# Gathering whole rows into half the partitions, and turning them with eight transpositions

## The chip, the cores and the metric

One core of a Trainium2 chip runs the kernel. The metric is device time in microseconds (us) of one execution; lower is better. TensorE does the matrix products, VectorE (DVE) and ScalarE (ACT) the elementwise work, GpSimd (POOL) issues the DMAs whose addresses come from data, and SyncE (SP) issues the others. All DMAs of the core, whichever engine issues them, are carried out by its 16 DMA engines.

## The reference

One inference step of a one-layer encoder over 512 new frames and 64 sample frames: 576 tokens of 1024 channels, float32. After norms, an input projection and two token mixers comes the part that matters here, a mixture of experts:

```python
hf = h.reshape(ntok, d)                              # ntok 576, d 1024
experts, weights = hier_route(hf, ...)               # 2 of 32 experts for each token
gate = xb @ w_gate[e]                                # xb: the tokens of expert e
up = xb @ w_up[e]
yb = (jax.nn.silu(gate) * up) @ w_down[e]            # hidden width 512
out = jnp.einsum('nkd,nk->nd', y, weights)           # h + out is returned
```

Each expert has three float32 matrices of 2 MB (1024x512, 1024x512, 512x1024), so the 32 experts have 201 MB of weights, and each token's row of h is needed twice, once for each of its two experts.

## The kernel before

**Stages.** Up to about 365 us the kernel does the projections, pooling and attention. Until about 445 us it adds the mixer's output to h, writes h to a scratch array in DRAM as half rows (`hn_dram`, two rows of 512 channels for each token, 2 KB each), and routes the tokens. The rest, about half of the span, is the loop over the 32 experts.

**One expert is one block of 64 slots.** A table (`idx`) made from the routing says, for each slot and block, which rows of `hn_dram` belong there. 1152 of the 2048 slots hold a token; the index of an empty slot lies past the end of the array, and its row is not moved. Extra blocks, for experts with more than 64 tokens, exist in code under a branch on their number.

**The steps of block e on TensorE**, in this order: `wide` (the gate and up products, line 1632; block 0 has its own form at line 1652), `turn_x` for block e+1 (line 1615), `turn_hidden` for block e (line 1664), `down` (line 1679). `wide` waits for the gate and up matrices, `down` for the down matrix and for the hidden rows. In between, ScalarE takes the gate product through silu (line 1139), VectorE multiplies it with the up product into `hid` (line 2112); after `turn_x` VectorE copies the turned rows with a gain into `xT` (line 2055), after `turn_hidden` it copies `hidT` (line 2117); after `down` ScalarE scales the output rows into `yb` (line 1143).

**Gather and scatter.** POOL issues, for each block, one indirect DMA that brings its rows into `xg` (line 840) and one that adds its output rows to `y` in DRAM (line 847). The gather of block e+2 is issued when `turn_x` of block e is done, so two blocks' rows are kept, in `xg[:, 0, :]` and `xg[:, 1, :]`: partitions 0 to 63 hold the left half rows of the 64 tokens, partitions 64 to 127 the right half rows. `turn_x` turns each 64x64 piece by a matrix product with an identity, 16 products in a block, the two halves in two corners of the array. The profile shows two MATMUL and two LDWEIGHTS records for each float32 product, so 32 for a block.

**Weights.** SP issues the weight loads in order of use, each into one of 11 places of 2 MB, as soon as the product that used the place before is done. The last three experts' matrices come in parts (the gate and up matrices of block 31 in four, its down matrix in two), and the products of those blocks wait for each part by itself.

**Start of the loop.** When the table is ready (`table_out`, set by the VectorE instruction at line 2082), POOL issues the first two gathers. SP issues the gate load of block 3 when the first gather has landed, and the up load of block 4 when `down` of block 0 is done. `turn_x` of block 0 waits for the first gather and for the table of shares (line 2096).

Of the kernel before, what the change touches and what calls it, by code (L numbers as in the profile page):

```python
# [8 lines left out]
I32 = mybir.dt.int32  # L9
U32 = mybir.dt.uint32  # L10
ALU = mybir.AluOpType
# [3 lines left out]
P = 128  # L15
BANK = 512
D = 1024
KD = D // P
# [10 lines left out]
TOK = SEQ + SAMP  # L29
ALL = TOK + META  # L30
HALF_D = D // 2
UW = META + SEQ + POOL_STATE + SAMP
GROUPS, PER_GROUP, EXPERTS = 4, 8, 32
# [3 lines left out]
SLOTS = 64  # L37
J = -(-TOK // SLOTS)
EXTRA = TOK * TOP // SLOTS
NBLK = EXPERTS + EXTRA  # L40
# [89 lines left out]
def build(nc, x_prompt, x_sample, cache_k, cache_v, state_pool, meta, norm_mix, w_in, q_norm, k_norm, pool_mix,  # L130
          pool_scale, w_pool_out, w_sb_out, w_o, norm_ffn, w_rg, b_rg, w_re, b_re, w_gate, w_up, w_down,
          y_out, nk_prompt, nv_prompt, np_prompt, nk_sample, nv_sample, np_sample, hn_dram):
    with ExitStack() as ctx:
# [7 lines left out]
        place = [base]  # L141

        def sb(name, shape, dt=F32):
            n = 4 if dt != BF16 else 2
            for s in shape[1:]:
                n *= s
            off = place[0]
            place[0] += (n + 31) // 32 * 32
            return nc.alloc_sbuf_tensor_at(name, shape, dt, offset=off)
# [12 lines left out]
        ident = sb("ident", [P, P])  # L162
# [130 lines left out]
        hidT = sb("hidT", [P, KF, SLOTS])  # L293
        hT = nc.alloc_sbuf_tensor_at("hT", [P, 2, KD // 2, P], F32, offset=place[0])
        yb = sb("yb", [P, 2, HALF_D])
        xg = sb("xg", [P, 2, HALF_D])
        xT = sb("xT", [P, 2, KD, SLOTS])
        square2 = nc.alloc_sbuf_tensor_at("square2", [P, HALF_D], BF16, offset=place[0])
        silu = sb("silu", [P, F // 2])
# [9 lines left out]
        small = sb("small", [P, 6, TILES])  # L309
        share = sb("share", [P, TILES, TOP])  # L310
        roots = sb("roots", [P, 6, TILES])
        assert place[0] <= u_off and u_off + 4 * SLOT <= region, (place[0], u_off, region)
        assert top <= 229344, top
        ps = ctx.enter_context(nc.psum_tensor("ps", [P, 8, BANK], F32))
# [2 lines left out]
        def banks(b, lo, hi, rows=P, first=0):  # L317

            return psf[first:first + rows, b * BANK + lo:b * BANK + hi]
# [392 lines left out]
        def _(pool):  # L712
# [103 lines left out]
            pool.tensor_tensor(router[:, :, :], router[:, :, :],  # L816
                               gain_e[:, :].unsqueeze(2).to_broadcast([P, KD, GROUPS + EXPERTS]), ALU.mult).then_inc(router_scaled, 1)
            pool.wait_ge(g_made, 2 * COLS)
            pool.memset(xg[:, :, :], 0.0).then_inc(xg_init, 1)
            y_rows = y_out.rearrange("(t h) n -> t h n", h=2)  # L820
            for t in range(TILES):
                n = TOK_ROWS[t]
# [3 lines left out]
                pool.wait_ge(h_moved[t], 48)  # L826
            pool.wait_ge(h_stored, 16 * TILES)
            pool.wait_ge(xg_init, 1)
            pool.wait_ge(table_out, 1)

            last_row = pool.to_reg(2 * TOK - 1)

            def reached(semaphore, value):

                pool.wait_ge(semaphore, value)
                pool.sem_inc(pool_passed, 1)

            def gather(rows, odd, done):

                pool.indirect_dma_start(out=xg[:, odd, :], out_offset=None, in_=hn_dram,  # L840
                                        in_offset=bass.IndirectOffsetOnAxis(ap=rows.bitcast(U32), axis=0),
                                        bounds_check=last_row, oob_is_err=False).then_inc(done, 16)

            def scatter(e, rows, odd, done):

# [5 lines left out]
            def block_rows(e):  # L851
                return idx[:, e:e + 1]

            gather(block_rows(0), 0, gathered[0])
            gather(block_rows(1), 1, gathered[1])

            def around(e, odd, fetch=True, first=False):

                if fetch:
                    reached(eT_made, e + 1)  # L860
                    gather(block_rows(e + 2), odd, gathered[odd])
                if not first:
                    reached(scattered[odd], (e - odd) * 8)
                if e == 1:
                    pool.wait_ge(y_stored, 16 * TILES)
                if e > 0:
                    scatter(e - 1, block_rows(e - 1), 1 - odd, scattered[1 - odd])
# [11 lines left out]
            with pool.If(n_extra > 0):  # L879
                pool.wait_ge(scattered[1], 16 * (EXPERTS // 2))  # L880
                pool.wait_ge(extra_out, 1)
                with pool.Fori(0, EXTRA) as i:
                    with pool.If(i < n_extra):
                        pool.tensor_copy(in_rows[:, :], idx[:, bass.ds(i + EXPERTS, 1)])
                        pool.tensor_copy(out_wgt[:, 0:1], wgt[:, 0, bass.ds(i + EXPERTS, 1)])
                        pool.tensor_copy(out_wgt[:, 1:2], wgt[:, 1, bass.ds(i + EXPERTS, 1)]).then_inc(extra_rows, 1)
                        reached(extra_rows, i + 1)
                        gather(in_rows[:, :], 0, extra_gathered)
                        scatter(i + EXPERTS, in_rows[:, :], 0, extra_scattered)
                        reached(extra_scattered, i * 16 + 16)  # L890

# [271 lines left out]
        def _(pe):  # L1163
# [445 lines left out]

            def turn_x(odd):  # L1610

                for c in range(KD):
                    for s in range(2):
                        rows = slice(s * SLOTS, (s + 1) * SLOTS)
                        last = pe.matmul(banks(odd, c * SLOTS, (c + 1) * SLOTS, SLOTS, s * SLOTS),  # L1615
                                         xg[rows, odd, :].rearrange("p (f c) -> p c f", c=KD)[:, c, :], ident[rows, rows],
                                         start=True, stop=True, skip_group_check=True)
                last.then_inc(eT_made, 1)

            def wide(e, odd, gate, up, parts=0):  # L1620
# [70 lines left out]
            for e in range(EXPERTS):  # L1691
                odd = e % 2
# [40 lines left out]
        def _(dve):  # L1733
            count = [0]

            def link(ins):

                count[0] += 1
                ins.then_inc(step, 1)
                dve.wait_ge(step, count[0])  # L1740
# [323 lines left out]
            for t in (0, 1):  # L2064
# [14 lines left out]
            choose(2)  # L2079
            slots(2)  # L2080
            dve.wait_ge(rows_tabled, 3)
            dve.tensor_scalar(idx[:, 0:EXPERTS], banks(6, 0, EXPERTS), -1.0, unused[:, :], ALU.mult,
                              ALU.add).then_inc(table_out, 1)
            dve.wait_ge(route_e, 3)
# [41 lines left out]
            with dve.If(n_extra > 0):  # L2126
                kt = TOP * TILES
                dve.wait_ge(down_made, EXPERTS)
                link(dve.tensor_tensor(x_prod[:, :, :], hot[:, :, :, :].rearrange("p t k e -> p (t k) e"),
                                       ebase[:, 0, :].unsqueeze(1).to_broadcast([P, kt, EXPERTS]), ALU.mult))  # L2130
                link(dve.tensor_reduce(x_base[:, :], x_prod[:, :, :], AX.X, ALU.add))
                over = [P, kt, J - 1]
                dve.tensor_scalar(x_past[:, :], rank[:, :], float(SLOTS), None, ALU.is_ge)
                link(dve.tensor_tensor(x_steps[:, :, :], rank[:, :].unsqueeze(2).to_broadcast(over),
                                       iota_j[:, :].unsqueeze(1).to_broadcast(over), ALU.is_ge))
                link(dve.tensor_reduce(x_blk[:, :], x_steps[:, :, :], AX.X, ALU.add))
                link(dve.scalar_tensor_tensor(out=rank[:, :], in0=x_blk[:, :], scalar=-float(SLOTS), in1=rank[:, :],
                                              op0=ALU.mult, op1=ALU.add))
                link(dve.tensor_tensor(x_blk[:, :], x_blk[:, :], x_base[:, :], ALU.add))
                link(dve.tensor_tensor(x_blk[:, :], x_blk[:, :], x_past[:, :], ALU.mult))  # L2140
                link(dve.tensor_scalar(x_blk[:, :], x_blk[:, :], -1.0, None, ALU.add))
                dve.tensor_tensor(x_hot[:, :, :], iota_r[:, :].unsqueeze(1).to_broadcast([P, kt, 2 * SLOTS]),
                                  rank[:, :].unsqueeze(2).to_broadcast([P, kt, 2 * SLOTS]), ALU.is_equal)
                link(dve.tensor_tensor(x_blk_hot[:, :, :], iota_e[:, 0:EXTRA].unsqueeze(1).to_broadcast([P, kt, EXTRA]),
                                       x_blk[:, :].unsqueeze(2).to_broadcast([P, kt, EXTRA]), ALU.is_equal))
                for t in range(TILES):
                    b = x_blk_hot[:, 2 * t:2 * t + 2, :]
                    dve.tensor_scalar(x_val[:, 2 * t:2 * t + 2, 0, :], b, token[:, t:t + 1], None, ALU.mult)
                    dve.tensor_tensor(x_val[:, 2 * t:2 * t + 2, 1, :], b,
                                      share[:, t, :].unsqueeze(2).to_broadcast([P, TOP, EXTRA]), ALU.mult)  # L2150
                    last = dve.tensor_scalar(x_val[:, 2 * t:2 * t + 2, 2, :], b, roots[:, 4, t:t + 1], None, ALU.mult)
                last.then_inc(extra_in, 1)
                dve.wait_ge(extra_tabled, 1)
                dve.tensor_scalar(idx[:, EXPERTS:], banks(1, 0, EXTRA), -1.0, unused[:, :], ALU.mult, ALU.add)
                link(dve.tensor_copy(wgt[:, :, EXPERTS:],
                                     banks(1, EXTRA, 3 * EXTRA).rearrange("p (v b) -> p v b", v=2)))
                dve.sem_inc(extra_out, 1)
                with dve.Fori(0, EXTRA) as i:
                    with dve.If(i < n_extra):
                        take_x(i + EXPERTS, 0)  # L2160
                        dve.wait_ge(extra_rows, i + 1)
                        take_up(i + EXPERTS, 0, out_wgt[:, 1:2])
                        take_hidden(i + EXPERTS, 0)
# [38 lines left out]
```

## Time and profile before

| | |
|---|---|
| median of 3 runs | 939.94 us (938.84 to 940.37) |
| the profiled execution's own time | 940.99 us |
| its span, first to last instruction | 939.2 us |
| mean granted TensorE clock | 0.972 of full speed |
| busy share of the span | PE 93%, PE weight loads 63%, DVE 29%, ACT 23%, POOL 13% |

The span lies 1.8 us inside the execution's own time, and that execution took 1.05 us more than the median. Times in the trace are counted from the span's start. PE is TensorE's matrix products, PEld its weight loads.

### The profile page before, as it was taken

To read this page: it belongs to the slowest core of one execution; us is meant where nothing else is said; L and a number is where in the kernel's file an instruction comes from. 1 tells how busy PE (TensorE), PEld (TensorE's weight loads), DVE (VectorE), ACT (ScalarE), POOL (GpSimd) and SP (SyncE) were. 2 spreads that over 40 slices of the span, in tenths; PEclk is the share of its full clock that TensorE was granted. 3 is DMA by queue.
4 is the path that set the end of the run, shared out by engine and by line. 5 is a ranking of instruction groups with operands and counts; after the bars stand their busy time and mean duration, and the time that the engine had idled before them with its cause. 6 is when DMAs were issued, how large, how long until landed. Compare 5 with 4: busy or idle time off the path is not lost.

```text
span 939.2 us, 13698 instructions
## 1 busy us (share of the span) xinstructions
PE 872.5 (93%) x5940; PEld 590.7 (63%) x5940; DVE 272.4 (29%) x526; ACT 212.8 (23%) x398; POOL 124.9 (13%) x136
## 2 busy tenths in 40 slices
PE   4999998999999999997899999999999999888994
PEld 3787886788889998785645455454454554444451
DVE  5654355446464455107301011010110110101010
ACT  4422336345444333124000000000000000000000
POOL 6010034000000000000111112111211211111101
PEclk9999999999999999997799999999999999999997
DMA  9242203121213444995889999999999999999992
GB/s 278 73 142 90 68 13 121 35 68 35 68 34 102 147 136 163 364 347 189 351 345 415 419 418 414 421 409 416 415 415 418 418 418 415 415 417 414 415 400 69
DMA packets 61293, 251.49 MB, mean 268 GB/s; under 512 B 8081, under 2 KB 32705, under 8 KB 48560
## 3 DMA queue, kind: packets, MB, share of 16 engines
q1 hardware_dynamic: 50752, 234.83, 62.7%
q0 software_dynamic: 9440, 15.76, 6.3%
q8 instruction: 48, 0.79, 0.3%
q10 hardware_dynamic: 1040, 0.00, 0.1%
q14 instruction: 13, 0.11, 0.0%
HBM read 242.30 MB, written 15.59 MB: 275 GB/s over the span
## 4 chain that ended last, share of the span: by engine, by line
PE 89%; DVE 5%; issue 3%; ACT 1%; DMA 1%; POOLq 0%; SPq 0%; DVEq 0%; ACTq 0%
PE ps L1632 23%; PE ps L1226 16%; PE ps L1679 14%; PE ps L1615 7%; PE ps L1193 4%; PE ps L1194 4%; PE ps L1195 4%; PE ps L1664 3%; PE ps L1218 3%; PE ps L1323 2%; PE ps L1582 1%; PE ps L1395 1%; PE ps L1571 1%; PE ps L1372 1%; PE ps L1652 1%
## 5 line engine op out<-in xcount | busy, mean ns | idle before, releaser
L1632 PE MATMUL ps<-whole,xT 128*64 128x512 f32 x992 | 219.1, 592 | 7.5 <-issue 7.5
L1632 PEld LDWEIGHTS ps<-whole,xT 128*64 128x64 f32 x992 | 84.5, 137 | 136.7 <-issue 136.7
L1679 PE MATMUL ps<-whole,hidT 128*64 128x512 f32 x512 | 127.0, 640 | 18.4 <-issue 17.3
L2112 DVE SCALAR_TENSOR_TENSOR hid<-ps,wgt,silu 128x256 f32<-128x256 f32 x32 | 15.5, 484 | 371.1 <-ACT silu L1139 371.1
L1679 PEld LDWEIGHTS ps<-whole,hidT 128*64 128x64 f32 x512 | 42.8, 146 | 78.9 <-issue 78.2
L1615 PEld LDWEIGHTS ps<-ident,xg 64*64 64x64 f32 x1024 | 63.9, 212 | 25.3 <-issue 24.7
L1226 PE MATMUL ps<-hn_hi,gate_high 128*128 128x288 f32 x256 | 77.4, 302 | 0.3 <-ACT mixedT L1026 0.3
L847 POOL DMA_INDIRECT out_y_dram<-yb,idx x32 | 50.5, 1577 | 191.6 <-ACT yb L1143 166.3
L1226 PE MATMUL ps<-hn_lo,gate_high 128*128 128x288 f32 x256 | 75.6, 295 | 0.0
L1226 PE MATMUL ps<-hn_hi,gate_low 128*128 128x288 f32 x256 | 75.3, 294 | 0.0
L1143 ACT ACTIVATE yb<-ps,wgt 128x512 f32<-128x512 f32 x32 | 22.0, 687 | 227.3 <-PE ps L1679 227.3
L1615 PE MATMUL ps<-ident,xg 64*64 64x64 f32 x1024 | 68.4, 284 | 0.4 <-DVE wgt L2096 0.4
L840 POOL DMA_INDIRECT xg<-hn_dram,idx x32 | 33.5, 1047 | 220.6 <-PE ps L1615 199.3
L1139 ACT ACTIVATE silu<-ps,wgt 128x256 f32<-128x256 f32 x32 | 15.1, 473 | 198.2 <-PE ps L1632 198.2
L1193 PE MATMUL ps<-ring_r,hn_hi 128*128 128x512 f32 (+1 forms) x120 | 48.6, 405 | 4.7 <-DVE hn_lo L1768 4.7
L1226 PEld LDWEIGHTS ps<-hn_hi,gate_high 128*128 128x128 f32 x256 | 48.1, 188 | 0.6 <-issue 0.4
L1226 PEld LDWEIGHTS ps<-hn_lo,gate_high 128*128 128x128 f32 x256 | 48.1, 188 | 0.1
L1226 PEld LDWEIGHTS ps<-hn_hi,gate_low 128*128 128x128 f32 x256 | 48.2, 188 | 0.0
L1194 PE MATMUL ps<-ring_r,hn_hi 128*128 128x512 f32 (+1 forms) x120 | 47.8, 398 | 0.0
L1195 PE MATMUL ps<-ring_r,hn_lo 128*128 128x512 f32 (+1 forms) x120 | 47.6, 397 | 0.0
L1858 DVE TENSOR_TENSOR_SCAN keep<-keep,zeros 128x144 f32<-128x144 f32 (+4 forms) x36 | 35.0, 972 | 36.5 <-ACT keep L992 36.4
L1664 PE MATMUL ps<-ident,hid 64*64 64x64 f32 x512 | 36.0, 280 | 1.5 <-DVE hid L2112 1.5
(279 smaller groups left out, 1173.9 us busy)
## 6 DMA issues: line engine op xcount, KB each, us to landing
whole<-in_w_down_dram SPq DMA_DIRECT2D x31, 2048.0 KB, 27.8
whole<-in_w_gate_dram SPq DMA_DIRECT2D x29, 2048.0 KB, 27.2
whole<-in_w_up_dram SPq DMA_DIRECT2D x29, 2048.0 KB, 26.2
gate_raw<-in_w_in_dram SPq DMA_DIRECT2D x16, 512.0 KB, 4.3
ring<-in_w_in_dram SPq DMA_DIRECT2D x3, 2048.0 KB, 8.5
ring<-in_w_o_dram SPq DMA_DIRECT2D x2, 2048.0 KB, 8.0
whole<-in_w_gate_dram SPq DMA_DIRECT2D x4, 1024.0 KB, 42.7
whole<-in_w_up_dram SPq DMA_DIRECT2D x4, 1024.0 KB, 40.6
```

What stands on the lines that cost most here:

```text
L840: pool.indirect_dma_start(out=xg[:, odd, :], out_offset=None, in_=hn_dram, in_offset=bass.IndirectOffsetOnAxis(ap=rows.bitcast(U32), axis= ...
L847: pool.indirect_dma_start(out=y_out, in_=yb[:, odd, :], in_offset=None, out_offset=bass.IndirectOffsetOnAxis(ap=rows.bitcast(U32), axis=0) ...
L1193: pe.matmul(out, x_high, high[:, k, :], start=first, stop=False)
L1194: pe.matmul(out, x_high, low[:, k, :], start=False, stop=False)
L1195: return pe.matmul(out, x_low, high[:, k, :], start=False, stop=last)
L1218: last = pe.matmul(out, w[:, k, m * P:(m + 1) * P], x[:, k, j * ALL // 2:(j + 1) * ALL // 2], start=(k + part == 0), stop=(k == KD - 1 and ...
L1226: last = pe.matmul(out, w[:, k, :], x[:, k, tokens(f)], start=(k + part == 0), stop=(k == chunks - 1 and part == 2), skip_group_check=True)
L1615: last = pe.matmul(banks(odd, c * SLOTS, (c + 1) * SLOTS, SLOTS, s * SLOTS), xg[rows, odd, :].rearrange("p (f c) -> p c f", c=KD)[:, c, :] ...
L1632: last = pe.matmul(out, xT[:, odd, k, :], w, start=(k == 0), stop=(k == KD - 1), skip_group_check=True)
L1664: last = pe.matmul(banks(4 + odd, c * SLOTS, (c + 1) * SLOTS, SLOTS, s * SLOTS), hid[rows, :].rearrange("p (f c) -> p c f", c=KF)[:, c, :] ...
L1679: last = pe.matmul(banks(6 + odd, 0, BANK, SLOTS, s * SLOTS), hidT[:, k, :], w[:, k, s * HALF_D:(s + 1) * HALF_D], start=(k == 0), stop=(k ...
L1858: link(dve.tensor_tensor_scan(kp[:, lo:CW][:, ::-1], kp[:, lo:CW][:, ::-1], zeros[:, lo:CW], 1.0, ALU.mult, ALU.add))
```

## The change

The gather now brings whole rows of 4 KB, one for each of the 64 slots, so that the rows of a block lie in 64 partitions; even blocks use partitions 0 to 63 of `xg`, odd blocks 64 to 127. `xg` has the same bytes as before. A second table, `token_of`, holds the tokens' numbers for it; it is made by one more VectorE instruction ahead of that of `idx`, and POOL waits for both. `turn_x` becomes eight transpositions of 64x128 instead of 16 products of 64x64. The scatter keeps its table and its half rows. The extra blocks get the same in their branch.

```diff
-        xg = sb("xg", [P, 2, HALF_D])
+        xg = sb("xg", [P, D])
...
+        token_of = sb("token_of", [P, NBLK], I32)
...
-            pool.wait_ge(table_out, 1)
+            pool.wait_ge(table_out, 2)
...
+            last_token = pool.to_reg(TOK - 1)
+            h_whole = hn_dram.rearrange("(t h) n -> t (h n)", h=2)
...
-            def gather(rows, odd, done):
-
-                pool.indirect_dma_start(out=xg[:, odd, :], out_offset=None, in_=hn_dram,
-                                        in_offset=bass.IndirectOffsetOnAxis(ap=rows.bitcast(U32), axis=0),
-                                        bounds_check=last_row, oob_is_err=False).then_inc(done, 16)
+            def gather(tokens_of, odd, done):
+
+                place = slice(odd * SLOTS, (odd + 1) * SLOTS)
+                pool.indirect_dma_start(out=xg[place, :], out_offset=None, in_=h_whole,
+                                        in_offset=bass.IndirectOffsetOnAxis(ap=tokens_of[0:SLOTS, :].bitcast(U32), axis=0),
+                                        bounds_check=last_token, oob_is_err=False).then_inc(done, 16)
...
+            def block_tokens(e):
+                return token_of[:, e:e + 1]
...
             def turn_x(odd):
 
+                rows = slice(odd * SLOTS, (odd + 1) * SLOTS)
                 for c in range(KD):
-                    for s in range(2):
-                        rows = slice(s * SLOTS, (s + 1) * SLOTS)
-                        last = pe.matmul(banks(odd, c * SLOTS, (c + 1) * SLOTS, SLOTS, s * SLOTS),
-                                         xg[rows, odd, :].rearrange("p (f c) -> p c f", c=KD)[:, c, :], ident[rows, rows],
-                                         start=True, stop=True, skip_group_check=True)
+                    last = pe.transpose(banks(odd, c * SLOTS, (c + 1) * SLOTS),
+                                        xg[rows, :].rearrange("p (f c) -> p c f", c=KD)[:, c, :], ident[rows, rows])
                 last.then_inc(eT_made, 1)
...
             dve.wait_ge(rows_tabled, 3)
+            dve.tensor_scalar(token_of[:, 0:EXPERTS], banks(6, 0, EXPERTS), -0.5, float(TOK), ALU.mult,
+                              ALU.add).then_inc(table_out, 1)
             dve.tensor_scalar(idx[:, 0:EXPERTS], banks(6, 0, EXPERTS), -1.0, unused[:, :], ALU.mult,
                               ALU.add).then_inc(table_out, 1)
```

## Rows read from the trace of the kernel before

**Rows 1.** The page's second part: busy tenths and GB/s in 40 slices.

```profile
PE   4999998999999999997899999999999999888994
DMA  9242203121213444995889999999999999999992
GB/s 278 73 142 90 68 13 121 35 68 35 68 34 102 147 136 163 364 347 189 351 345 415 419 418 414 421 409 416 415 415 418 418 418 415 415 417 414 415 400 69
```

**Rows 2.** The chain that ended last, one block of the loop: start, us, what.

```profile
485.52 3.65 PE ps L1679 x16
489.18 6.87 PE ps L1632 x32
496.04 2.07 PE ps L1615 x32
498.11 0.96 PE ps L1664 x16
499.06 0.58 issue
...
527.88 5.35 PE ps L1679 x16
```

**Rows 3.** The same chain, four waits ahead of `wide`, and the last block.

```profile
820.63 2.79 issue
...
869.40 1.69 issue
...
913.67 6.88 PE ps L1632 x32
...
921.63 1.20 PE ps L1664 x16
...
928.70 0.02 issue
```

**Rows 4.** Stretches: busy us (instructions) of PE, PEld, DVE, ACT, POOL, clock, DMA share, GB/s.

```profile
500.00:600.00 100.00, 96.54 (x654) 48.51 (x652) 10.08 (x19) 8.12 (x14) 17.34 (x13) 0.97 1.01 418
...
840.00:860.00 20.00, 17.80 (x118) 8.56 (x116) 1.60 (x3) 1.16 (x2) 3.59 (x3) 1.00 1.02 419
```

**Rows 5.** DMA queues from 500 to 800 us: packets, MB, share of 16 engines' time.

```profile
q1 hardware_dynamic: 8137, 118.57, 92.9%
q0 software_dynamic: 4637, 6.05, 8.3%
```

**Rows 6.** Timeline of the last block: its last weight loads and what follows.

```profile
917.77 0.17 PEld L1632 LDWEIGHTS ps<-whole,xT 128*64 128x64 f32 x2 [0.26 <-issue]
918.48 0.32 PEld L1632 LDWEIGHTS ps<-whole,xT 128*64 128x64 f32 x4 [0.54 <-issue]
...
921.63 1.17 PE L1664 MATMUL ps<-ident,hid 64*64 64x64 f32 x16 [1.08 <-DVE hid L2112]
```

**Rows 7.** The last up part of block 31: SP's issue, and us from issue to landing.

```profile
895.27 8.06 SPq L604 DMA_DIRECT2D whole<-in_w_up_dram  x1
...
whole<-in_w_up_dram SPq DMA_DIRECT2D x1, 512.0 KB, 23.1
```

**Rows 8.** Timeline, transpositions of early stages: TensorE's and their weight loads.

```profile
36.41 0.72 PE L1172 MATMUL ps<-ident,xn 80*128 80x80 f32 x8
399.59 0.55 PEld L1486 LDWEIGHTS ps<-ident,h 64*128 64x128 f32 x4 [0.35 <-issue]
```

**Rows 9.** Stretches of 1 us at the loop's start, columns as in rows 4.

```profile
451.00:452.00 1.00, 1.00 (x7) 1.00 (x6) 0.00 (x0) 0.00 (x0) 0.00 (x0) 0.50 0.06 17
474.00:475.00 1.00, 1.00 (x8) 0.48 (x6) 0.00 (x0) 0.00 (x0) 0.00 (x0) 1.00 0.22 88
475.00:476.00 1.00, 1.00 (x8) 0.38 (x5) 0.00 (x0) 0.69 (x1) 0.00 (x0) 1.00 0.01 4
```

**Rows 10.** Timeline of the loop's start, by engine.

```profile
445.93 0.25 DVE L2082 TENSOR_SCALAR idx<-ps,unused 128x32 int32<-128x32 f32 x1 [2.14 <-PE ps L1525]
446.10 0.17 DVE L2037 TENSOR_REDUCE small<-eg 128x5 f32<-128x20 f32 x1
447.15 1.11 POOL L840 DMA_INDIRECT xg<-hn_dram,idx  x1 [11.39 <-DVE idx L2082]
453.95 2.19 PE L1615 MATMUL ps<-ident,xg 64*64 64x64 f32 x32 [0.39 <-DVE wgt L2096]
475.09 0.33 SPq L598 DMA_DIRECT2D whole<-in_w_up_dram  x1
```

**Rows 11.** DMA queues: 40 to 50 us (first row), 446 to 456 us (second).

```profile
q1 hardware_dynamic: 262, 0.54, 18.1%
q0 software_dynamic: 160, 0.28, 9.2%
```

More of the change, by code:

```diff
@@ L311, in build @@
         roots = sb("roots", [P, 6, TILES])
+        token_of = sb("token_of", [P, NBLK], I32)
+        in_tokens = sb("in_tokens", [P, 1], I32)
         assert place[0] <= u_off and u_off + 4 * SLOT <= region, (place[0], u_off, region)
@@ L818, in _ @@
             pool.wait_ge(g_made, 2 * COLS)
-            pool.memset(xg[:, :, :], 0.0).then_inc(xg_init, 1)
+            pool.memset(xg[:, :], 0.0).then_inc(xg_init, 1)
             y_rows = y_out.rearrange("(t h) n -> t h n", h=2)
@@ L852, in block_rows @@
                 return idx[:, e:e + 1]
-            gather(block_rows(0), 0, gathered[0])
-            gather(block_rows(1), 1, gathered[1])
+            def block_tokens(e):
+                return token_of[:, e:e + 1]
+            gather(block_tokens(0), 0, gathered[0])
+            gather(block_tokens(1), 1, gathered[1])
             def around(e, odd, fetch=True, first=False):
@@ L860, in around @@
                     reached(eT_made, e + 1)
-                    gather(block_rows(e + 2), odd, gathered[odd])
+                    gather(block_tokens(e + 2), odd, gathered[odd])
                 if not first:
@@ L884, in _ @@
                         pool.tensor_copy(in_rows[:, :], idx[:, bass.ds(i + EXPERTS, 1)])
+                        pool.tensor_copy(in_tokens[:, :], token_of[:, bass.ds(i + EXPERTS, 1)])
                         pool.tensor_copy(out_wgt[:, 0:1], wgt[:, 0, bass.ds(i + EXPERTS, 1)])
@@ L887, in _ @@
                         reached(extra_rows, i + 1)
-                        gather(in_rows[:, :], 0, extra_gathered)
+                        gather(in_tokens[:, :], 0, extra_gathered)
                         scatter(i + EXPERTS, in_rows[:, :], 0, extra_scattered)
@@ L2154, in _ @@
                 dve.tensor_scalar(idx[:, EXPERTS:], banks(1, 0, EXTRA), -1.0, unused[:, :], ALU.mult, ALU.add)
+                dve.tensor_scalar(token_of[:, EXPERTS:], banks(1, 0, EXTRA), -0.5, float(TOK), ALU.mult, ALU.add)
                 link(dve.tensor_copy(wgt[:, :, EXPERTS:],
```

## The prediction, before the result was known

> **What bounds the kernel now.** I began with the slices of the page [rows 1]. TensorE reads 9 almost everywhere and the chain of waits runs through it, so at first sight its time is the kernel's time. But from about the middle of the span the DMA row reads 9 too, at 410 to 420 GB/s: two things look full at once, and the question is which of them sets the end.
>
> The chain, in order of time, gives TensorE's pace [rows 2]: down 3.65 us, wide 6.87, turn_x 2.07, turn_hidden 0.96, an idle 0.58 before the next down, together 14.13 us for a block. The DMA queues give the other pace [rows 5]: in 300 us SP's queue moved 118.57 MB. A block's three matrices are 3 x 2048 KB = 6.29 MB, so this is 18.8 blocks, 15.9 us each, while TensorE did 21. The DMA share of the stretches is 1.01 or 1.02 [rows 4]: the engines had no idle time to give. The weights are thus the slower stream, and TensorE lives off its lead, the 11 places filled beforehand. The chain shows the lead used up: from 820 to 871 us, four blocks, wide begins after idle times of 1.3 to 2.8 us (the first and the last of the four: [rows 3]), which the profile calls "issue" because the wait is on a DMA.
>
> The last block decides. Its weight loads come every 0.43 us, then one is late: idle 0.54 us, at 918.48 [rows 6]. That is where the last of its four parts is needed, and the last up part, issued at 895.27, landed 23.1 us later, at 918.4 [rows 7]. So the end of the kernel is the landing of the last gate and up part, plus 20.7 us of work to the end of the span at 939.2. TensorE's pace before that is covered.
>
> **The change, part by part.**
>
> turn_x. It removes 32 records of each kind for a block, 2.07 us from its first to the start of turn_hidden [rows 2], and adds eight transpositions with 64 columns. From below: eight transpositions of 80 rows show 0.72 us of busy time [rows 8], with the last one's pipeline in it. From above: four weight loads of 64x128 with strided columns take 0.55 us [rows 8], so eight about 1.1 us. It hardly matters which, since turn_hidden also waits for silu and hid: in the last block, which has no turn_x, it starts at 921.63, 1.07 us after wide ends (913.67 + 6.88 = 920.55) [rows 3, 6]. TensorE's block shrinks by 2.07 - 1.07 = 1.0 us to 13.1, and 31 such blocks are 31 us. I book none of it: the weights' 15.9 us cover it, and each block's wide will wait 2.8 us instead. With that cover gone it would be worth the 31 us.
>
> Start of the loop, where the DMA engines are not yet full. At 474 to 476 us their share falls to 0.22 and 0.01, 1.77 us of idle engines [rows 9], because SP issues the up load of block 4 only when down of block 0 is done, at 475.09 [rows 10]. Block 0's first turn_x takes 2.19 us there [rows 10], at the low clock (0.50 in the stretch at 451 [rows 9]); eight transpositions at about 1.1 us save 1.1. The new VectorE instruction ahead of idx delays the table by one issue step, 0.17 us (445.93 to 446.10 [rows 10]), and the shares with it. That leaves 0.9 us of idle closed; turn_x of block 1 saves nothing, as hid of block 0, behind a table load of ScalarE, ends later than it anyway. Everything behind SP's load moves up, and as the engines are full from then on, so does the end. Bounds 0 (the clock rises later) and 1.77. I take 1.0, as the turn could also be shorter.
>
> The first gather. SP's gate load of block 3 waits for it, and the engines idle at 451 (share 0.06 [rows 9]). Its POOL instruction takes 1.11 us for 128 rows [rows 10]; with 64 rows I expect about half, less the 0.17 us for the later table. Of this up to 0.4 us could arrive; bounds -0.2 and 0.4, I take 0.2. The other gathers are issued earlier, by the shorter turn_x, and used two blocks later: nothing on either path. No DMA is moved past another on SP's or POOL's queue.
>
> Gathers beside the full engines. The bytes stay; 2304 pieces of 2 KB (1152 filled slots, two halves) become 1152 of 4 KB. What a piece costs beyond its bytes: 262 pieces of 2 KB took 18.1% of 16 x 10 us, 110 ns each [rows 11]; 8137 packets, mostly of 16 KB, took 92.9% of 16 x 300 us [rows 5], and counting only the 7237 full ones 616 ns each, 77 ns for 2 KB. The 33 ns between, 1152 times, over 16 engines, are 2.4 us. The lower bound is 0, if the engines hide a piece's cost behind another's bytes, as the shares above 1 hint. I take the middle, 1.2 us. The Trainium skill (DMA: Bandwidth & Descriptors, section "Why small descriptors are slow (HBM only)") puts a fixed cost of about 3 cycles on each packet beside its 32-byte beats; with its 850 MHz fabric this is an estimate of 1152 x 3.5 ns / 16 = 0.25 us, so that the sum below would be 1.6 instead of 2.5 us.
>
> The tail. The late part costs the last block at most the 0.28 us by which that load is later than the rhythm [rows 6]; TensorE with 2.8 us in hand will stand ready for it. I take 0.1 us.
>
> Sum: 1.0 + 0.2 + 1.2 + 0.1 = 2.5 us. The profiled execution's own 940.99 us becomes 938.5, its span of 939.2 us 936.7. That execution is 1.05 us above the median of the runs shown, so against the median of 939.94 the forecast is **937.4 us**, 0.27% less.
>
> **The rivals.**
>
> *Nothing arrives.* The DMA engines set the end and neither the hole nor the pieces give anything: 939.9 less the tail's 0 to 0.3, so 939.6 to 939.9. For it: the shares of 1.01 and more in full stretches [rows 4]. Against it: the hole [rows 9] is caused by a wait that does shorten.
>
> *The 64-partition gather is slow (the slower side).* All gathers of an even block now write into half the partitions, of an odd block into the other half. If those writes share paths that the 128-partition form did not, a gather holds the engines longer, and since they are full, each block's weights are late by that. Two gathers took 9.2% of 16 x 10 us [rows 11], 7.4 us of engine time each, 0.46 us over 16 engines. At twice that, 30 blocks lose 13.8 us, and without the 1.2 us of the pieces the time is 937.4 + 1.2 + 13.8 = 952 us; a loss of 0.12 us a block (3.7 over 30) already eats the gain. Against it: neighbours may fill the paths left free, as gathers and weights are mixed at all times. No row of before shows a gather into 64 partitions. The Trainium skill (SBUF — State Buffer, section "Can I just issue two DMAs to hit both halves?") speaks for it: only one transfer over all 128 partitions reaches all 16 ports, and it prefers 32 partitions over 64.
>
> *The low clock.* TensorE will be idle more: 2.8 us ahead of each wide. At 527.88 a down took 5.35 us instead of 3.65 [rows 2], a price of 1.7 us for one low stretch. One in each block makes TensorE's block 14.8 us, still under 15.9, and costs only where the last block meets it, after its last part: 937.4 + 1.7 = 939.1 us. Two make 16.5 us, above the weights, and 30 x 0.6 = 18 us more, 955. Against it: after the idle 2.79 us at 820.63 the clock stayed at 1.00, as in the stretch behind it [rows 3, 4].
>
> *TensorE sets the pace after all.* Then the 31 us arrive: 909 us. The wait in the last block [rows 6] and the DMA shares [rows 4] speak against it; only the chain's large share of TensorE speaks for it.
>
> **How the numbers follow.** Forecast (DMA sets the end, some microseconds earlier, 934 to 938.1): 0.47. Nothing arrives: 0.23. Slow gather, 941 to 952: 0.17. Low clock: one stretch at the end 0.08, two in each block 0.02. TensorE's pace: 0.03. A change of 0.2%, 1.9 us, is about what a measurement of this kernel can tell from none, so faster means under 938.1. Faster: 0.47 + 0.03 = 0.50. Same: 0.23 and the single low stretch 0.08, less 0.02 of the latter that reaches above 941.8: 0.29. Slower: 0.17 + 0.02 + 0.02 = 0.21. For the range, the bounds of the four terms together give 0 - 0.2 + 0 + 0 and 1.77 + 0.4 + 2.4 + 0.3, so 935.1 to 940.1; for the forecast alone I put 934 to 938.1, as a run to run spread of some 1.5 us comes on top (938.84 to 940.37). The 8 in 10 must take in a part of the slow gather: 933 to 943 us, which leaves out the upper part of it, the two low stretches and TensorE's pace, less than 0.2 in all.
>
> **What would show it.** Right: turn_x of 0.5 to 1.1 us; turn_hidden held by hid; wide waiting 2 to 3 us in nearly every block once the lead is used up, and sooner than 820 us; the same 410 to 420 GB/s; no hole at 474 to 476; the last up part landing 2 to 3 us earlier, and the work behind it 20.7 us as before. Wrong: a lower rate of the weights between 500 and 800 us (slow gather), a granted clock below 0.95 there (low clock), or wide without waits at a pace of 13.1 us. If the last part lands earlier but the end doesn't, the tail was mis-sized.

## The result, and the profile of the changed kernel

The changed kernel takes 966.36 us (median of 4 runs, 966.08 to 967.73) where the kernel before takes 940.15 us on the same chip (4 runs, 938.84 to 942.47): a ratio of 1.0275, 95% interval 1.0258 to 1.0292. It is 2.75% slower. The forecast was 937.4 us, in a range of 933 to 943. The profiled execution took 966.12 us with a span of 964.4 us, 25.2 us more than the 939.2 us of before.

The page's slices come first, as for [rows 1]: busy tenths of TensorE, its granted clock, DMA share, GB/s.

```profile
PE   5999998999999999996999999887788779798884
PEclk9999999999999999995999999999999899989998
DMA  9132212212125238857999999999999999999982
GB/s 274 69 137 88 66 34 98 66 35 66 34 67 152 78 110 349 316 228 280 382 395 393 391 392 388 388 397 404 396 407 404 403 388 403 389 403 387 387 320 61
```

The DMA row reads 9 to the end, as before. What it moved in the meantime is less: 387 to 407 GB/s where [rows 1] have 409 to 421. TensorE, 9 almost to the end of [rows 1], now falls to 7 and 8. The stretches say the same (columns as in [rows 4]):

```profile
500.00:600.00 100.00, 95.58 (x530) 44.50 (x528) 11.19 (x21) 8.57 (x15) 19.28 (x15) 0.98 1.01 390
600.00:700.00 100.00, 82.48 (x436) 36.88 (x434) 9.59 (x18) 6.97 (x12) 15.19 (x12) 0.95 1.02 397
...
500.00:800.00 300.00, 260.85 (x1390) 117.85 (x1388) 30.37 (x57) 22.51 (x39) 49.67 (x39) 0.95 1.01 396
```

The first line is the important one. From 500 to 600 us TensorE is busy for 95.58 us of 100, at a clock of 0.98, and yet the rate is already 390 GB/s where [rows 4] have 418, at the same DMA share. So the engines are not slow because TensorE returns places late (a place is the room for one weight matrix): the rate fell first, and TensorE's waits came after it. The queues, as in [rows 5], with the gathers' issues (KB each, median us to landing):

```profile
q1 hardware_dynamic: 7739, 112.76, 92.9%
q0 software_dynamic: 4444, 5.75, 8.3%
...
whole<-in_w_up_dram SPq DMA_DIRECT2D x20, 2048.0 KB, 51.3
...
xg<-hn_dram,token_of POOLq DMA_INDIRECT x19, 8.9
```

The share of each queue is what it was, 92.9% and 8.3%. The weights' queue moved 112.76 MB in that share instead of 118.57. With 6.29 MB a block this is 16.7 us for a block, against 15.9. If all of this falls on the weights, a block's 384 pieces of 16 KB each hold an engine 0.8 x 16 / 384 = 33 ns longer. From 476 us to 918 us the lower rate costs an estimated 442 x (118.57 / 112.76 - 1) = 22.8 us, most of the 25.2.

One block on the chain that ended last (start, us, what), before the waits begin, and the turn of the same block from the timeline:

```profile
482.65 3.65 PE ps L1686 x16
486.30 6.88 PE ps L1639 x32
493.20 0.48 ACT silu L1148
493.71 0.50 DVE hid L2121
494.25 1.17 PE ps L1671 x16
495.43 0.57 issue
```

```profile
479.75 1.09 PE L1623 MATMUL ps<-ident,xg 64*128 64x64 f32 x8
```

`turn_x` is off the chain: eight records take 1.09 us, and `turn_hidden` at 494.25 waits for silu and hid instead. From one `down` to the next are 13.35 us, 0.78 less than the 14.13 us of [rows 2]. Later in the same chain the lead is used up:

```profile
621.49 2.19 issue
...
654.05 3.89 issue
...
687.12 5.77 issue
692.89 8.44 PE ps L1639 x32
...
754.61 4.52 issue
759.13 9.45 PE ps L1639 x32
...
890.61 37.48 DMA whole<-in_w_up_dram
928.22 3.67 PE ps L1639 x16
...
939.96 6.88 PE ps L1639 x32
...
949.62 3.68 PE ps L1686 x16
```

The reader is to see three things. The first long wait comes at 621 us, 200 us sooner than that of [rows 3]. The long waits come at every second block up to 790 us, as much as 5.77 us, with 0 to 1.5 us ahead of the blocks between; a `wide` of 8.4 to 10 us stands behind most of the long ones, where an undisturbed one takes 6.88. And the end hangs on one transfer: block 30's last up part lands at 928.1 us, where before block 31's landed at 918.4 [rows 6, 7]. Behind it stand the second half of one block and the whole of the next. Block 31's own last up part, issued at 920.79, took 23.3 us and landed at 944.1, 25.7 us later than before; its `wide` began at 939.96 and needs that part for its last quarter only, from 944.9 us on, so it did not wait.

The hole at the loop's start is gone (the section on why says how); the stretches that answer to [rows 9]:

```profile
474.00:475.00 1.00, 1.00 (x8) 0.44 (x6) 0.00 (x0) 0.00 (x0) 0.45 (x1) 1.00 1.12 356
475.00:476.00 1.00, 1.00 (x8) 0.42 (x6) 0.00 (x0) 0.00 (x0) 1.00 (x1) 1.00 0.89 360
```

### The profile page after: what moved, and what is told of

Same layout as the page of the kernel before. It is cut to its first block, busy times and chain, and to the rows that moved or that the text cites. A ratio compares the mean times of both kernels' runs of the same rounds, so it can differ in the third digit from the quotient of the medians.

```text
span 964.4 us, 12164 instructions
## 1 busy us (share of the span) xinstructions
PE 861.3 (89%) x5172; PEld 561.2 (58%) x5172; DVE 272.5 (28%) x527; ACT 213.2 (22%) x398; POOL 121.5 (13%) x136
## 4 chain that ended last, share of the span: by engine, by line
PE 77%; issue 6%; DVE 6%; DMA 4%; SPq 3%; ACT 3%; POOLq 0%; DVEq 0%; ACTq 0%
PE ps L1639 21%; PE ps L1235 15%; PE ps L1686 11%; DMA whole<-in_w_up_dram 4%; PE ps L1202 4%; PE ps L1203 4%; PE ps L1204 4%; PE ps L1671 3%; PE ps L1227 3%; SPq L606 2%; PE ps L1332 1%; DVE hid L2121 1%; ACT silu L1148 1%; PE ps L1591 1%; PE ps L1404 1%
## 5 line engine op out<-in xcount | busy, mean ns | idle before, releaser
L1639 PE MATMUL ps<-whole,xT 128*64 128x512 f32 x992 | 233.8, 625 | 40.7 <-issue 37.6
L845 POOL DMA_INDIRECT xg<-hn_dram,token_of x32 | 31.2, 975 | 236.7 <-PE ps L1623 215.3
L1623 PEld LDWEIGHTS ps<-ident,xg 64*128 64x128 f32 x256 | 30.6, 200 | 25.3 <-issue 24.7
L1671 PEld LDWEIGHTS ps<-ident,hid 64*64 64x64 f32 x512 | 33.1, 210 | 9.4 <-DVE hid L2121 9.4
```

Source lines behind the costliest of these rows:

```text
L845: pool.indirect_dma_start(out=xg[place, :], out_offset=None, in_=h_whole, in_offset=bass.IndirectOffsetOnAxis(ap=tokens_of[0:SLOTS, :].bit ...
L1623: last = pe.transpose(banks(odd, c * SLOTS, (c + 1) * SLOTS), xg[rows, :].rearrange("p (f c) -> p c f", c=KD)[:, c, :], ident[rows, rows])
L1639: last = pe.matmul(out, xT[:, odd, k, :], w, start=(k == 0), stop=(k == KD - 1), skip_group_check=True)
L1671: last = pe.matmul(banks(4 + odd, c * SLOTS, (c + 1) * SLOTS, SLOTS, s * SLOTS), hid[rows, :].rearrange("p (f c) -> p c f", c=KF)[:, c, :] ...
```

## The experiments

The main theory after this result: the weights come slower because a gather writes into only 64 partitions, a half of them. Its rivals: the larger pieces (4 KB), the number of gathers, the alternation of the halves, and TensorE's own rhythm. Every ratio below is against the kernel before, run on the same chip. The profile rows shown are the stretch from 500 to 800 us, with the columns of [rows 4], unless said otherwise.

**The same whole rows into all 128 partitions.** Of the changed kernel; one gather brings the 4 KB rows of two blocks, the even block's to partitions 0 to 63 and the odd block's to 64 to 127. The turn and the pieces stay.

```diff
-                    gather(block_tokens(e + 2), odd, gathered[odd])
+                if fetch and odd:
+                    reached(eT_made, e + 1)
+                    gather_pair((e + 1) // 2)
...
+                pool.indirect_dma_start(out=xg[:, :], out_offset=None, in_=h_whole,
+                                        in_offset=bass.IndirectOffsetOnAxis(ap=pair_of[:, j:j + 1].bitcast(U32), axis=0),
```

> The changed kernel, but one gather brings the whole 4 KB rows of two blocks at once, the even block's into partitions 0 to 63 and the odd block's into 64 to 127; the eight transpositions of a block stay. Half-span theory (a gather that fills only 64 partitions uses the DMA paths badly and holds back the weights): the rate between 500 and 800 us returns from 396 to about 416 GB/s and the time to 934 to 940 us. Piece theory (4 KB pieces hold the engines longer than 2 KB pieces): still 396 GB/s and about 966 us. Pace theory (a TensorE that is done sooner fills the queues and so slows the DMAs): about 966 us.

Measured: 937.97 us against 940.68, ratio 0.9968 [0.9957, 0.9980]: 0.3% faster than before, and the lowest median here of a kernel that computes everything, though not told apart from the 938.37 us of partitions 32 to 95 below. Its stretch, then the end of its chain:

```profile
500.00:800.00 300.00, 276.70 (x1512) 126.88 (x1510) 33.59 (x63) 24.38 (x42) 43.54 (x31) 0.97 1.02 417
```

```profile
894.77 23.14 DMA whole<-in_w_up_dram
918.04 1.95 PE ps L1641 x8
...
922.76 3.68 PE ps L1688 x16
```

The rate is back at 417 GB/s. Whole rows, 4 KB pieces and eight transpositions are all still there, so none of them is the cause. Of the 3.0 us that its span is shorter than that of [rows 3, 6], only 0.5 come from an earlier landing (917.9 instead of 918.4); 1.7 come from the last `down`, which runs here at a clock of 1.00 and takes 3.68 us, where that of before took 5.38 at 0.68; the rest lies behind the last scatter's issue.

**The slow form put into the kernel before.** Each gather of 128 rows split into two of 64, one for partitions 0 to 63 and one for 64 to 127, each of 2 KB half rows.

```diff
-                pool.indirect_dma_start(out=xg[:, odd, :], out_offset=None, in_=hn_dram,
+                for s, table in enumerate((idx, right)):
+                    half = slice(s * SLOTS, (s + 1) * SLOTS)
+                    pool.indirect_dma_start(out=xg[half, odd, :], out_offset=None, in_=hn_dram,
```

> The kernel before, but its gather of 128 half rows is issued as two gathers of 64 half rows, one into partitions 0 to 63, one into 64 to 127; bytes, pieces of 2 KB and the turn as before. Half-span theory in its form that each 64-partition gather clashes by itself: slower, 395 to 405 GB/s and 955 to 970 us. In its form that only the imbalance of a whole block between the halves counts: 940 to 945 us, as both halves get the same within about a microsecond. Piece theory and pace theory: 940 us.

Measured: 971.44 us against 940.68, ratio 1.0330 [1.0315, 1.0345].

```profile
500.00:800.00 300.00, 270.36 (x1852) 134.87 (x1850) 30.40 (x57) 22.73 (x39) 69.04 (x59) 0.98 1.01 395
```

That is 1.4 us above the range that was expected, at the expected rate. The bytes, the pieces and the partitions that are reached in a block are those of before; the gather's form alone brings the loss, 30.8 us. It has twice as many gathers, though, which the next run excludes. (Here and in the next run the branch for extra blocks gathers nothing.)

**Twice as many gathers, all over 128 partitions.** Of the kernel before; two gathers of 1 KB quarter rows in place of one.

```diff
+                for s in range(2):
+                    pool.indirect_dma_start(out=xg[:, odd, s * HALF_D // 2:(s + 1) * HALF_D // 2], out_offset=None, in_=h_quarters,
+                                            in_offset=bass.IndirectOffsetOnAxis(ap=quarter[:, s, rows:rows + 1].bitcast(U32), axis=0),
```

> The kernel before, but its gather is issued as two gathers over all 128 partitions, each of 1 KB pieces (a quarter row), same bytes. It is the control of e2_two64, which has the same number of DMAs. If the number of DMAs was what made e2_two64 slow: about 970 us. Clash and imbalance theory: both gathers fill all partitions, so only the smaller pieces cost; at most 2304 more pieces of 33 ns over 16 engines, 4.8 us: 940 to 945 us.

Measured: 941.22 us against 940.42, ratio 1.0012 [0.9996, 1.0027].

```profile
500.00:800.00 300.00, 286.31 (x1996) 144.99 (x1992) 32.49 (x61) 24.38 (x42) 76.06 (x63) 0.99 1.02 415
```

The number of gathers is not the cause. The run also bounds the price of pieces: 2304 more of them, and 32 more gathers, cost some 1.1 us (0.0012 x 940.4), by the interval between -0.4 and 2.5, so it can't be told from nothing. The 1.1 us would be 1.1 x 16 / 2304 = 8 ns a piece; the 33 ns that the prediction read out of [rows 5, 11] would be 4.8 us, outside the interval.

**TensorE's saving alone.** Of the kernel before; every second of the turn's 16 products is left out, and with it half of each turned block. No gather is changed.

```diff
-                    for s in range(2):
+                    for s in range(c % 2, c % 2 + 1):
```

> The kernel before with every second of the 16 products of the turn left out (so half of each turned block is stale), its gather untouched: TensorE alone is given the time that the change saves it. DMA-bound theory: turn about 1.1 us, waits ahead of the wide products grow, 938 to 939.5 us. Pace theory: the rate falls below 405 GB/s and the time grows past 955 us. If TensorE set the pace: about 910 us.

Measured: 938.56 us against 940.68, ratio 0.9976 [0.9964, 0.9988].

```profile
500.00:800.00 300.00, 275.42 (x1658) 127.09 (x1654) 32.16 (x61) 24.38 (x42) 54.12 (x41) 0.97 1.02 417
```

```profile
894.48 23.14 DMA whole<-in_w_up_dram
917.76 1.95 PE ps L1632 x8
...
922.48 3.68 PE ps L1679 x16
```

A shorter turn is worth 2.1 us, not 31, and TensorE waits here as well (275.42 us busy of 300) without the rate falling. So the DMA engines do set the end, and neither a shorter turn nor TensorE's waiting is what slows the weights. Of the 2.5 us of its span, the landing gives 0.8 (894.48 + 23.14 = 917.62) and the last `down` 1.7 again.

**Always the lower half.** Of the changed kernel; every gather to partitions 0 to 63, so that the halves don't alternate. With one place for all blocks' rows, the gather of block e+1 is issued when `turn_x` of block e is done, one block ahead instead of two. The turn covers all 128 partitions. Both serve the next runs too.

```diff
-                place = slice(odd * SLOTS, (odd + 1) * SLOTS)
+                place = slice(0, 64)
...
+                    last = pe.matmul(banks(odd, c * SLOTS, (c + 1) * SLOTS),
+                                     xg[:, :].rearrange("p (f c) -> p c f", c=KD)[:, c, :], ident[:, 0:64],
```

> The changed kernel, but the gathers of all blocks go to partitions 0 to 63, each issued when the turn of the block before is done; the turn is eight products over all 128 partitions with 64 columns of the identity. Half-span theory, imbalance form (what counts is how much more one half gets than the other, and alternate blocks even part of it out): slower than the changed kernel, 980 us or more. Half-span theory, clash form (each 64-row gather clashes by itself, wherever it goes): about 966 us. Piece theory: about 966 us.

Measured: 1052.01 us against 940.68, ratio 1.1196 [1.1180, 1.1212]. It settles nothing on the gathers, as the turn had become dear (timeline: start, us, engine, line, tile, records):

```profile
611.35 4.02 PE L1621 MATMUL ps<-ident,xg 128*128 128x64 f32 x16
```

With 4.02 us for the turn, and `down` mostly at 4.82 to 6.37 us, TensorE had become the bound: it was busy for 290 of the 300 us. The run was made again with a cheap turn: eight transpositions of all 128 partitions, of which the 64 wanted columns are used.

```diff
+                    last = pe.transpose(banks(0, c * P, (c + 1) * P),
+                                        xg[:, :].rearrange("p (f c) -> p c f", c=KD)[:, c, :], ident[:, :])
```

> The changed kernel, but the gathers of all blocks go to partitions 0 to 63, each issued when the turn of the block before is done; the turn is eight transpositions of all 128 partitions into two banks, of which 64 columns are used, so that TensorE stays under the weights' pace. Clash theory (the rows of any 64-row gather are written by other DMA engines than those that bring the weights into the same partitions, and hold them up): about 966 us, 396 GB/s, as in the changed kernel, or slower if clashes in one half add up. Imbalance theory (one half's engines carry the whole gather, and alternate blocks even it out): 980 us or more. Piece theory, already weak: 966 us.

Measured: 967.24 us against 940.42, ratio 1.0282 [1.0265, 1.0300].

```profile
500.00:800.00 300.00, 263.18 (x1400) 118.41 (x1398) 30.41 (x57) 22.75 (x39) 49.66 (x39) 0.94 1.01 397
```

Time and rate are those of the changed kernel: whether the halves alternate or one takes all makes no difference. Had the rows' bytes burdened only the engines of one half, the one-sided form would have been the worse.

**The same 64 rows, 32 partitions higher.** Two places in the code differ from the run above.

```diff
-                place = slice(0, 64)
+                place = slice(32, 96)
...
-                ...rearrange("p (c n) -> p c n", c=KD)[:, :, 0:64],
+                ...rearrange("p (c n) -> p c n", c=KD)[:, :, 32:96],
```

> As e4b_low_half, but the 64 rows go to partitions 32 to 95, so that each gather fills a part of both halves; row count, piece size, transpositions and issue times are the same. Clash theory: if the engines take four rows each in order, then in this place the order is that of the weights, each engine writes where its weights go, and the time is that of the kernel before less the gain, 936 to 941 us at 416 GB/s. Imbalance theory: both halves get the same, 936 to 941 us too. If a gather of 64 rows is slow by its row count alone, wherever it goes: 966 us.

Measured: 938.37 us against 940.42, ratio 0.9982 [0.9970, 0.9994].

```profile
500.00:800.00 300.00, 273.72 (x1484) 124.66 (x1484) 32.45 (x61) 23.91 (x41) 53.01 (x42) 0.97 1.02 416
```

28.9 us, and 19 GB/s, for the place of 64 rows and nothing else. So it is not the number of partitions, nor of rows in a gather, nor that gathers are issued one block ahead.

**Two more places.** The same edit with partitions 36 to 99, and with 48 to 111.

> As e5_middle, but the 64 rows go to partitions 36 to 99, four partitions further; they still lie in both halves, 28 and 36. Clash theory: now each DMA engine's four rows fall among partitions whose weights another engine brings, so the gather is slow again: about 396 GB/s and 955 to 970 us. If what counted in e5_middle was only that both halves take part: 937 to 942 us at 416 GB/s.

> As e5_middle and e9_shift_by_4, but the 64 rows go to partitions 48 to 111, sixteen further than in the middle place. If four rows in order go to each engine, every engine is off its own place here as it was at 36 to 99, but now four groups of eight partitions get rows from two engines each instead of one, and four get none instead of one. Clash theory, mismatch form (only being off its own place counts): as at 36 to 99, 950 to 956 us. Clash theory, crowding form (how many places get two engines' rows counts): between that and the 967 us of partitions 0 to 63, where eight are doubled: 957 to 967 us. If only the share of the halves counted (16 and 48 of the 64 here): between too, which does not tell it from crowding.

Measured: 953.24 us against 940.57, ratio 1.0137 [1.0120, 1.0154], and 956.07 us against 939.77, ratio 1.0167 [1.0150, 1.0184]. The two stretches:

```profile
500.00:800.00 300.00, 265.97 (x1454) 121.52 (x1452) 31.99 (x60) 23.89 (x41) 50.79 (x40) 0.98 1.02 404
```

```profile
500.00:800.00 300.00, 266.86 (x1453) 121.43 (x1449) 31.99 (x60) 23.41 (x41) 50.79 (x40) 0.98 1.02 402
```

Against partitions 32 to 95, a step of four costs 14.9 us, a step of sixteen 17.7 us, and the lower half 28.9 us. The step of four met neither of the two forms of the theory: it costs more than nothing and about half of the whole loss. The step of sixteen, at 956.07 us, lies between its two forms too, just above 950 to 956 and below 957 to 967. It costs 2.8 us more than the step of four: the loss grows with the distance, but far from in proportion.

**No rows at all.** In the changed kernel, and in the kernel before, every index of the table points outside of h, so that the gathers are issued and waited for but move nothing; the experts work on zeros.

```diff
-dve.tensor_scalar(token_of[:, 0:EXPERTS], banks(6, 0, EXPERTS), -0.5, float(TOK)
+dve.tensor_scalar(token_of[:, 0:EXPERTS], banks(6, 0, EXPERTS), 0.0, float(TOK)
```

> The changed kernel, but the table of its gathers names no row, so that the gathers move nothing and the experts work on zeros; all DMAs are still issued. The price of the gathered rows in the changed kernel is its 966.4 us less this time. If all of the slowdown comes from the moving of these rows (clash, imbalance or piece theory): about 12 us under the kernel before, the 7.4 us of engine time a block that the gathers took there, so 924 to 930 us and a price of 36 to 42 us. If the issue of 64-row gathers were slow in itself: above 950 us.

> The kernel before, but a second table names no row for its gathers, which move nothing; the experts work on zeros. The price of the gathered rows there. Clash theory: much less than the 39 us that they cost in the changed kernel (966.4 less 927.0); by the 7.4 us of engine time that a gather of before took, 32 x 7.4 / 16 = 14.8 us, so 924 to 929 us, with the turn's 2 us on top that only e6_after_no_rows saves. If the rows' price is the same in both kernels: about 901 us.

Measured: 926.97 us against 940.42, ratio 0.9858 [0.9837, 0.9880], for the changed kernel without rows, and 930.87 us against 940.57, ratio 0.9888 [0.9869, 0.9907], for the kernel before without rows. The weights' queue from 500 to 800 us (packets, MB, share), of the one and of the other:

```profile
q1 hardware_dynamic: 8350, 121.59, 95.2%
```

```profile
q1 hardware_dynamic: 8349, 121.67, 95.3%
```

Without rows the two kernels load at the same rate. So the rows cost 966.36 - 926.97 = 39.4 us in the changed kernel and 940.57 - 930.87 = 9.7 us in the one before, four times as much for the same bytes in half as many pieces. The first price is within what was expected; the second is below it, as 930.87 us lies above the 924 to 929 expected. What is left of the change, 926.97 against 930.87, is 3.9 us in its favour, by the two ratios 2.8; their intervals overlap, so it is not clear of noise.

## Why the prediction was wrong

**What set the end** was read rightly: the DMA engines, by the landing of a late up part. A shorter turn was worth 2.1 us and not 31 when tried alone. In the changed kernel the part on the chain was block 30's, with block 31's 0.8 us from being late as well; the prediction had provided for the latter only.

**The step that failed is "Gathers beside the full engines".** It booked the changed gather as a gain of 1.2 us, by its fewer pieces, and held the place of the rows to be free in the sum. Measured, a row's bytes cost four times what they did, some 30 us. The rival of the slow gather had the right place (each block's weights are late) and the right sign to look for (a lower rate of the weights from 500 to 800 us: 396 GB/s instead of 416). Its price and its chance (0.17) were too low, and its mechanism was right in part. It had the gather itself hold the engines longer, "at twice" its own time, 13.8 us, a factor that no row gave. But the queue of gathers and scatters kept its share of 8.3%: 21.1 us of engine time for each of 18.8 blocks before, 22.2 for each of 17.9 now, which is 0.07 us over 16 engines. It is the weights' pieces that took longer, 0.8 us a block. Nor is it half the partitions as such, as 32 to 95 cost nothing. The measured loss over the forecast is 966.36 - 937.4 = 29.0 us. Its reason against, that gathers and weights are mixed and neighbours would fill the free paths, is refuted by the same lower rate.

The Trainium skill (SBUF — State Buffer, section "Can I just issue two DMAs to hit both halves?") was cited for this rival; the direction agrees, at 396 and 395 GB/s for gathers into halves. Its sentence that only one transfer over all 128 partitions reaches all 16 ports doesn't hold as a bound on this kernel: with gathers into the 64 partitions from 32 to 95 all DMAs together ran at 416 GB/s. By the table of the same page (section "Door 1: The DMA port swizzle (why `[64,N]` ≈ `[32,N]`)"), these 64 partitions do touch all 16 ports, four partitions on each; 36 to 99 load one port with eight, 48 to 111 four ports, and 0 to 63 eight ports. The measured times go in that order, 938, 953, 956 and 967 us, though not in proportion.

**What stays open.** Shown is that the place of the rows decides and that the price is paid in the weights' pieces. Not shown is what inside the engines holds them up: two of them writing to one port at a time, or an engine writing to another port than its own. The step of four speaks for the second (one port doubled, yet half of the whole loss); that the lower half costs twice as much speaks for the first. What each DMA engine did is not to be seen in the views of these traces.

**The pieces** were mis-sized: some 8 ns for one more piece, not 33, so the term is 1152 x 8 / 16 = 0.6 us and not 1.2, and not told from nothing. The difference between the two piece times of [rows 5, 11] did not carry over to the full engines. The estimate by the Trainium skill (DMA: Bandwidth & Descriptors, section "Why small descriptors are slow (HBM only)"), 3.5 ns, is the nearer of the two and lies inside that run's interval.

**The start of the loop** came out as forecast, but mostly by another way. The engines are not idle at 474 to 476 us, and SP's up load was issued at 472.99 instead of 475.09. The turn did save its 1.05 us (1.14 instead of 2.19), but block 0's `wide` then took 9.20 us instead of 8.54, as it began earlier at a low clock (0.50 from 454 to 457 us in both kernels): only 0.41 us was left when `down` of block 0 began. The other 1.7 us came from that `down`, which ran at a clock of 1.00, where that of before ran at 0.68. The line of the changed kernel, then that of before:

```profile
469.30 3.65 PE L1686 MATMUL ps<-whole,hidT 128*64 128x512 f32 x16 [0.62 <-DVE hidT L2126]
```

```profile
469.71 5.35 PE L1679 MATMUL ps<-whole,hidT 128*64 128x512 f32 x16 [0.62 <-DVE hidT L2117]
```

That is luck: the same `down` took 3.65 us with two gathers over 128 partitions, whose turn is that of before, and 5.35 with partitions 32 to 95. What the start is worth at the end stays open. The last part landed 0.5 us earlier with whole rows over 128 partitions and 0.8 with the half turn, where the sum had 2.4 and 1.0 for them, but in those two profiled executions the first turn itself began at 456.79 and 456.37 us, 2.8 and 2.4 us later than before.

**The first gather** was mis-sized, and its sign was wrong: its POOL instruction takes 1.05 us for 64 rows and 1.11 for 128, not half, and SP's gate load behind it was issued at 451.89 us, 0.5 later than before (451.38), where the sum had 0.2 earlier.

**TensorE's block** was mis-sized by 0.25 us, 13.35 instead of 13.1: `turn_x` is hidden as forecast, 1.09 us at the upper bound, but `turn_hidden` takes 1.17 us on the chain instead of 0.96. It now starts from a wait rather than right behind other products; in the last block of before, where it did so too, it took 1.20 us [rows 3].

**The waits** came sooner than at 820 us, as said, but at 621 us and mostly at every second block, up to 5.8 us, instead of 2 to 3 us in nearly each. With the half turn, where the rate is intact, they come from 693 us on, most of them 2.1 to 2.7 us.

**The low clock** had a chance of 0.1 and was seen: 0.91 from 700 to 900 us, in `wide` behind the long waits. The reason against it, the full clock behind the idle 2.79 us at 820.63, did not hold elsewhere: with the half turn, `wide` behind an idle 2.41 us at 692.89 ran at 0.82 and took 8.59 us. That kernel kept its rate and its time, so these stretches alone don't make the loss. Near the end they count a little: block 30's `down`, behind the deciding part, took 5.25 us instead of 3.65, of which block 31's part, landing at 944.1, leaves at most 0.8 us on the path. And there is a side that the prediction missed: before, the last `down` ran at 0.68 for 1.7 us more, and the "20.7 us of work to the end" held that. In the profiled executions of whole rows over 128 partitions and of the half turn it ran at 1.00, and that 1.7 us is the largest part of what they gain. It does not follow from the turn: with two gathers over 128 partitions it took 3.68 us as well, with partitions 48 to 111 5.38. So it is luck that 937.97 us for whole rows over 128 partitions comes close to the 937.4 of the forecast; the terms are others.

## What to carry to other kernels

Where the DMA engines are full, a small transfer is not priced by its own bytes, but by what it does to the large one beside it: the rows here are 2% of the bytes (1152 of 4 KB in 251 MB) and their place is worth 3% of the kernel. Of the forms tried here, a gather over all 128 partitions, such as two blocks in one, kept the rate; one of 64 rows kept it in only one of the places tried. Such a gather should be timed at more than one place before the layout around it is fixed. And a cost that no row of the trace shows belongs in the sum with both its bounds, not among the rivals at a factor chosen by hand.

## What the runs showed of the hardware

- Gathers of 64 rows of 4 KB beside weight loads at full rate: 416 GB/s in all with partitions 32 to 95, 404 with 36 to 99, 402 with 48 to 111, 397 with 0 to 63, 396 with the halves in turn.
- The DMA share stood at 1.01 and 1.02 and the weights' queue at 92.8 to 92.9% in the fast and in the slow form alike; only MB and GB/s tell them apart. A full busy share says nothing of how much is moved.
- A gather's instruction on POOL takes 0.98 us for 64 rows and 1.05 for 128 (means of 32): little hangs on the number of rows.
- Products of 128 by 64 on strided columns in place of transpositions took 4.02 us for 16 records, 0.25 us each, against 1.16 us for eight transpositions of all 128 partitions and 1.09 of 64.
